# Seven-product feed-forwards: a third output bank, additions first, and all seven products of a pair's first chunk in a row

### Which function is being tuned?

```python
D_MODEL = 1024
SEQ = 512
D_FF = 2816

def swiglu_2(h, w_gu, w_down):
    g, u = jnp.split(h @ w_gu, 2, axis=-1)
    return (jax.nn.silu(g) * u) @ w_down

def sandwich(x, fn, g_pre, g_post, shift, scale, gate, res_w):
    h = modulate_2(rmsnorm_2(x, g_pre), shift, scale)
    y = rmsnorm_2(fn(h), g_post)
    return x + res_w * gate[:, None, :] * y
```

### What does the change do?

Group g = 1 is computed directly, and seven products are used in g = 2 to 9. The outputs of the three feed-forwards rotate over the banks 5, 6 and 2. Bank 2 held S2 and S4 of a group's first chunk; now both chunks form S2 in bank 7, and S4 goes to a buffer in SBUF. TensorE computes the seven products of the first chunk, then five of the second, four whole outputs, the last two products, and four more outputs; before, A22 and S4 of the first chunk came after A11 and S2 of the second, and the first two outputs began with their first halves ahead of the wait for the hidden chunk. The remainders of both S4 move from VectorE to GpSimd (15 a group instead of 13, beside the last). On VectorE, pair_u and pair_v of the first chunk come first, the addition of u to both halves comes before the modulation products, and the sums of the inputs are formed at the end of g = 0, behind its additions, with all modulation products of that group ahead of its second product. Cut to its core, without most index arithmetic:

```diff
...
                     parts={"l0_ffn": X_PARTS, "l0_ffnc": C_PARTS}.get(name), held=name == "l0_ffnc",
-                    outs=(5, 6, 2) if name == "l0_ffn" else (5, 6))
+                    outs=(5, 6) if name == "l0_ffnc" else (5, 6, 2))
...
...
     ITEMS = 18
-    POOL_LOWS = [A11, S3, S1, A12, A22] + [PARTS + k for k in (A11, S3, S1, A12, A22)] + [OUT_Q, OUT_Q + 1, OUT_Q + 2]
-    DVE_LOWS = [S2, S4, PARTS + S2, PARTS + S4]
-    PE_ORDER = [A11, S2, S3, S1, A12, PARTS + A11, PARTS + S2, A22, S4, PARTS + S3, PARTS + S1, PARTS + A12, PARTS + A22, PARTS + S4]
-    SEVEN = NG - 2
+    POOL_LOWS = [A11, S3, S1, A12, A22, PARTS + A11, S4, PARTS + S3, PARTS + S1, PARTS + A12, OUT_Q, OUT_Q + 1, PARTS + A22,
+                 PARTS + S4, OUT_Q + 2]
+    DVE_LOWS = [S2, PARTS + S2]
+    PE_ORDER = [A11, S2, S3, S1, A12, A22, S4] + [PARTS + k for k in (A11, S2, S3, S1, A12, A22, S4)]
+    SLOT_ORDER = PE_ORDER[:12] + [OUT_Q, OUT_Q + 1] + PE_ORDER[12:] + [OUT_Q + 2, OUT_Q + 3]
+    HI_ORDER = [A11, S2, S3, S1, A12, A22, PARTS + A11, S4, PARTS + S2, PARTS + S3, PARTS + S1, PARTS + A12, OUT_Q, OUT_Q + 1,
+                PARTS + A22, PARTS + S4, OUT_Q + 2, OUT_Q + 3]
+    FIRST_SEVEN, LAST_SEVEN = 2, NG - 2
+    SEVEN = LAST_SEVEN - FIRST_SEVEN + 1
     Q_SLOTS = 10
...
...
             return down_sum[:, b, :]
-        if k in (S2, S4):
-            return down_bank(b)
+        if k == S2:
+            return down_bank()
+        if k == S4:
+            return down_last[:]
         return raw_quarter(c + 2 * b, k)
-    def down_bank(b):
-        return ps[:, (2, 7)[b], :]
+    def down_bank():
+        return ps[:, 7, :]
     def item_ready(act, f, c, g, k):
...
         def bank_free(n):
...
-        if g == 1:
+        if g == FIRST_SEVEN:
             pe.wait_ge(in_sums, 8 * f["index"])
...
         one(0, A12)
+        pe.wait_ge(u_c22, 2 * chunks_done(f, g, 0) + 2)
+        one(0, A22)
+        one(0, S4)
         pe.wait_ge(hid_ready, CREDIT + f["m"] + 2 * g + 1)
...
         one(1, S2)
-        pe.wait_ge(u_c22, 2 * chunks_done(f, g, 0) + 2)
-        one(0, A22)
-        one(0, S4)
         one(1, S3)
...
             low_there(pe, f, c, g, OUT_Q + b)
-        for n in range(2):
-            bank_free(n)
-            out_part(n, 0)
         pe.wait_ge(hid_ready, CREDIT + f["m"] + 2 * g + 2)
-        for n in range(2):
-            out_part(n, 1).then_inc(out_ready, 1)
-        for n in range(2, 4):
+        for n in range(4):
             bank_free(n)
...
     def seven_act(act, f, c, g):
+        more = g < LAST_SEVEN
         def ahead(k):
-            if g < SEVEN:
+            if more:
                 item_hi(act, f, c + 6, g + 1, k)
+        down_copy(act, f, g, 1)
+        seven_first_copy(act, f, g, 0)
         for k in (PARTS + S2, PARTS + S3, PARTS + S1):
             item_hi(act, f, c, g, k)
-        seven_first_copy(act, f, g, 0)
-        for k in (PARTS + A12, PARTS + A22, PARTS + S4):
+        seven_silu_first(act, f, g, 0)
+        item_hi(act, f, c, g, PARTS + A12)
+        item_hi(act, f, c, g, OUT_Q)
+        seven_silu_second(act, f, g, 0)
+        seven_first_copy(act, f, g, 1)
+        ffn_hidden_hi(act, f, 2 * g + 1, 0, c, 0)
+        for k in (OUT_Q + 1, PARTS + A22, PARTS + S4, OUT_Q + 2, OUT_Q + 3):
             item_hi(act, f, c, g, k)
-        seven_silu_first(act, f, g, 0)
-        item_hi(act, f, c, g, OUT_Q)
-        seven_first_copy(act, f, g, 1)
-        item_hi(act, f, c, g, OUT_Q + 1)
-        seven_silu_second(act, f, g, 0)
-        item_hi(act, f, c, g, OUT_Q + 2)
-        ffn_hidden_hi(act, f, 2 * g + 1, 0, c, 0)
-        item_hi(act, f, c, g, OUT_Q + 3)
-        if g < SEVEN:
+        if more:
             ahead(A11)
...
             prepare_last_act(act, f, c, 0)
-            prepare_last_act(act, f, c, 1)
         seven_silu_first(act, f, g, 1)
-        if g < SEVEN:
-            down_copy(act, f, g + 1, 1)
+        if more:
             ahead(A12)
...
         else:
+            prepare_last_act(act, f, c, 1)
+        seven_silu_second(act, f, g, 1)
+        if more:
+            ahead(PARTS + A11)
+            ahead(S4)
+        else:
             prepare_last_act(act, f, c, 2)
-        seven_silu_second(act, f, g, 1)
-        if g < SEVEN:
-            ahead(S4)
-            ahead(PARTS + A11)
         ffn_hidden_hi(act, f, 2 * g + 2, 0, c + 6, 0)
-        if g == SEVEN:
+        if not more:
             prepare_last_act(act, f, c, 3)
     def seven_s2(dve, f, c, g, b):
...
         raw_there(dve, c + 2 * b)
-        y = down_bank(b)
+        y = down_bank()
         nc.vector.tensor_tensor(y, y, raw_quarter(c + 2 * b, A11), ALU.subtract).then_inc(down_chain, 1)
     def seven_s4(dve, f, c, g, b):
-        dve.wait_ge(q_low_dve, before_items(f, g, 4) + 2 * b + 1)
-        y = down_bank(b)
-        nc.vector.tensor_tensor(y, raw_quarter(c + 2 * b, A12), y, ALU.subtract).then_inc(down_chain, 1)
+        i = chunks_done(f, g, b)
+        dve.wait_ge(q_low_dve, before_items(f, g, 2) + b + 1)
+        if i >= 1:
+            low_there(dve, f, c, g if b else g - 1, S4 if b else PARTS + S4)
+        nc.vector.tensor_tensor(down_last[:], raw_quarter(c + 2 * b, A12), down_bank(), ALU.subtract).then_inc(down_chain, 1)
     def seven_u(dve, f, g, b):
...
...
+        seven_u(dve, f, g, 0)
+        seven_s2(dve, f, c, g, 1)
+        seven_c22(dve, f, g, 0)
         item_low_dve(dve, f, c, g, PARTS + S2)
         seven_s4(dve, f, c, g, 1)
-        seven_u(dve, f, g, 0)
-        seven_c22(dve, f, g, 0)
-        item_low_dve(dve, f, c, g, PARTS + S4)
+        seven_third(dve, f, g, 0)
         mods(0)
+        seven_hidden(dve, f, g, 0)
         seven_u(dve, f, g, 1)
-        seven_hidden(dve, f, g, 0)
         ffn_hidden_lo(dve, f, 2 * g + 1, 0)
         seven_c22(dve, f, g, 1)
-        if g < SEVEN:
+        mods(1)
+        dve.wait_ge(out_free, f["free0"] + CREDIT + 8 * g)
+        for n in range(3):
+            add(n)
+        if g < LAST_SEVEN:
             seven_s2(dve, f, c + 6, g + 1, 0)
+        add(3)
+        if g < LAST_SEVEN:
             item_low_dve(dve, f, c + 6, g + 1, S2)
             seven_s4(dve, f, c + 6, g + 1, 0)
-        dve.wait_ge(out_free, f["free0"] + CREDIT + 8 * g)
-        for n in range(4):
-            add(n)
+        seven_third(dve, f, g, 1)
+        add(4)
         seven_hidden(dve, f, g, 1)
-        if g < SEVEN:
-            seven_s2(dve, f, c + 6, g + 1, 1)
-            item_low_dve(dve, f, c + 6, g + 1, S4)
-        for n in range(4, KC):
+        for n in range(5, KC):
             add(n)
         ffn_hidden_lo(dve, f, 2 * g + 2, 0)
-        mods(1)
     def down_pool(pool, f, c, g, b):
...
...
-    def seven_pool(pool, f, c, g):
-        down_pool(pool, f, c, g, 0)
-        for k in (A11, S3, S1):
-            item_low_pool(pool, f, c, g, k)
-        down_pool(pool, f, c, g, 1)
-        for k in POOL_LOWS[3:]:
-            item_low_pool(pool, f, c, g, k)
-        item_low_pool(pool, f, c, g, ITEMS - 1)
     def ffn_pool(pool, f, h):
...
         full_pool(pool, f, h, 0)
+        split_lo(pool, c0 + 4)
         full_pool(pool, f, h, 1)
-        split_lo(pool, c0 + 4)
+        split_lo(pool, c0 + 5)
+        split_lo(pool, c0 + 6)
         full_pool(pool, f, h, 2)
+        split_lo(pool, c0 + 7)
         full_pool(pool, f, h, 3)
-        for i in range(5, 8):
+        for i in range(8, 2 + 6 * FIRST_SEVEN):
             split_lo(pool, c0 + i)
-        for g in range(1, SEVEN + 1):
-            seven_pool(pool, f, c0 + 2 + 6 * g, g)
+        for g in range(FIRST_SEVEN, LAST_SEVEN + 1):
+            c = c0 + 2 + 6 * g
+            down_pool(pool, f, c, g, 0)
+            for k in POOL_LOWS[:5]:
+                item_low_pool(pool, f, c, g, k)
+            down_pool(pool, f, c, g, 1)
+            for k in POOL_LOWS[5:]:
+                item_low_pool(pool, f, c, g, k)
+            item_low_pool(pool, f, c, g, ITEMS - 1)
         for i in range(FFN_BLOCKS - RING, FFN_BLOCKS):
...
         def step(c, d, group):
             g, gd = group[:2]
-            if f["index"] > 0 and g > 0:
+            if f["index"] > 0 and g >= FIRST_SEVEN:
                 seven_act(act, f, c, g)
                 return
-            if f["index"] > 0:
+            if f["index"] > 0 and g == FIRST_SEVEN - 1:
                 split_hi(act, c + RING)
...
                 split_hi(act, c + RING + 1)
-                ffn_hidden_hi(act, f, 1, 0, None, 0)
-                item_hi(act, f, c + 6, 1, A11)
+                ffn_hidden_hi(act, f, 2 * g + 1, 0, c, 0)
+                down_copy(act, f, g + 1, 0)
                 in_sums_act(act, f)
-                down_copy(act, f, 1, 0)
-                for k in (S2, S3, S1):
-                    item_hi(act, f, c + 6, 1, k)
                 ffn_silu(act, f, c + 2, 0, 0)
-                down_copy(act, f, 1, 1)
-                for k in (A12, A22):
-                    item_hi(act, f, c + 6, 1, k)
```

(81 more changed lines are left out.)

### What does the profiler show before the change?

The page is one execution under the profiler, slowest core; times in us unless marked ns, Lnnn a source line. Parts: engine busy times, 40 slices in busy tenths (PEclk is TensorE's granted clock), DMA queues, the critical chain, the costliest instruction groups (busy, mean ns, idle before and its releaser), DMA issues. The chain is left out here.

```text
span 3051.4 us, 45625 instructions
## 1 busy us (share of the span) xinstructions
PE 2763.3 (91%) x17672; PEld 2453.7 (80%) x17672; DVE 1832.1 (60%) x3055; ACT 1257.7 (41%) x2315; POOL 1509.9 (49%) x982
## 2 busy tenths in 40 slices
PE   8989999999999999787889778889989999788888
PEld 6778888889998998677778677778877788677787
DVE  5787766776767784764566655565554423644444
ACT  3276432324453673333333333333455733333332
POOL 1333544445564333655664565565424444565563
PEclk7999999999999999898999899999999999999999
DMA  5324554435754222233343233343323222122221
GB/s 231 98 45 163 196 197 154 158 124 174 256 203 136 50 50 104 101 126 111 119 138 111 90 127 129 124 138 111 113 60 105 83 98 82 56 84 75 78 90 63
DMA packets 103923, 362.47 MB, mean 119 GB/s; under 512 B 12449, under 2 KB 14625, under 8 KB 102305
## 3 DMA queue, kind: packets, MB, share of 16 engines
q1 hardware_dynamic: 103714, 359.63, 35.1%
HBM read 338.61 MB, written 2.10 MB: 112 GB/s over the span
## 5 line engine op out<-in xcount | busy, mean ns | idle before, releaser
L333 POOL TENSOR_TENSOR w_lo<-raw,w_hi 128x1024 fp32r<-128x1024 f32 x259 | 655.9, 2538 | 680.7 <-ACT w_hi L327 623.3
L1159 POOL TENSOR_TENSOR w_lo<-raw,w_hi 128x512 fp32r<-128x512 f32 x261 | 347.7, 1336 | 301.2 <-ACT w_hi L1143 297.9
L327 ACT ACTIVATE w_hi<-raw 128x1024 fp32r<-128x1024 f32 x267 | 279.1, 1055 | 429.6 <-PE ps L356 387.2
L356 PE MATMUL ps<-ffn_hi,w_hi 128*128 128x512 f32 (+1 forms) x844 | 320.2, 379 | 136.9 <-DVE y L1452 92.9
L356 PE MATMUL ps<-h_hi,w_hi 128*128 128x512 f32 (+1 forms) x1096 | 363.2, 346 | 9.1 <-DVE h_lo L632 4.4
L356 PE MATMUL ps<-h_lo,w_hi 128*128 128x512 f32 (+1 forms) x1096 | 357.2, 341 | 0.0
L356 PE MATMUL ps<-h_hi,w_lo 128*128 128x512 f32 (+1 forms) x1096 | 357.1, 341 | 0.0
L356 PE MATMUL ps<-n_hi,w_hi 128*128 128x256 f32 (+1 forms) x880 | 304.8, 346 | 18.5 <-DVE n_lo L890 9.5
L356 PE MATMUL ps<-ffn_lo,w_hi 128*128 128x512 f32 (+1 forms) x844 | 313.2, 371 | 0.0
L356 PE MATMUL ps<-ffn_hi,w_lo 128*128 128x512 f32 (+1 forms) x844 | 311.9, 369 | 0.0
L356 PEld LDWEIGHTS ps<-ffn_hi,w_hi 128*128 128x128 f32 x844 | 167.3, 198 | 179.5 <-DVE y L1452 109.9
(11 more groups left out here) (393 smaller groups left out, 7369.7 us busy)
## 6 DMA issues: line engine op xcount, KB each, us to landing
raw<-w_stream SPq DMA_DIRECT2D x441, 512.0 KB, 3.4
modraw<-mod_stream SPq DMA_DIRECT2D x102, 512.0 KB, 5.2
mod_extra<-mod_stream SPq DMA_DIRECT2D x74, 512.0 KB, 5.3
mod_pair<-mod_first SPq DMA_DIRECT2D x7, 1024.0 KB, 12.5
l_qs<-l_q_hi SPq DMA_DIRECT2D x32, 128.0 KB, 2.3
l_qs<-l_q_lo SPq DMA_DIRECT2D x32, 128.0 KB, 2.3
l_qs<-l_q_hi SPq DMA_DIRECT2D x16, 192.0 KB, 2.9
l_qs<-l_q_lo SPq DMA_DIRECT2D x16, 192.0 KB, 3.5
```

Source lines behind the costliest of these rows:

```text
L327: nc.scalar.activation(w_hi[:, c % RING, :], raw[:, c % RING, :], ACT.Copy).then_inc(hi_ready, 1)
L333: nc.gpsimd.tensor_tensor(w_lo[:, c % RING, :], raw[:, c % RING, :], w_hi[:, c % RING, :].bitcast(F32), ALU.subtract).then_inc(lo_ready, 1)
L356: mm = nc.tensor.matmul(out, w[a], x[b][:, off:off + n], start=first and i == 0, stop=last and i == 2)
L1159: ins = nc.gpsimd.tensor_tensor(lo, item_raw(c, k), hi.bitcast(F32), ALU.subtract)
```

### How long did it take before?

| | before |
|---|---|
| median of 3 runs | 3055.93 us |
| profiled execution, its own time | 3053.14 us |
| its span | 3051.4 us |
| PE busy, share of the span | 2763.3 us, 91% |
| DVE busy | 1832.1 us, 60% |
| ACT busy | 1257.7 us, 41% |
| POOL busy | 1509.9 us, 49% |
| mean granted TensorE clock | 0.964 |
| granted clock, 1310 to 1345 us | 0.95 |
| granted clock, 1345 to 1380 us | 0.90 |
| granted clock, 1415 to 1450 us | 0.84 |
| POOL remainder of half a block (L1159), mean of 261 | 1336 ns |

### What was expected?

TensorE, not running dense, was taken to set the time. From 3056 us, 120 us of waits and 25 us of clock came off and 5 us for direct groups was added: 2916 us, 8 in 10 between 2860 and 2985.

### Faster or slower?

Faster: a run takes 3.6% less time than it did.

The median went from 3054.82 us (four runs) to 2943.94 us (four runs, 2942.74 to 2948.14). The ratio is 0.9639, with a 95% interval of 0.9623 to 0.9656. The profiled execution's span fell from 3051.4 to 2942.2 us.

The account below looks back on a forecast made before the run.

Parts of the forecast that it names:

- Where TensorE is bound: In seven-product groups: TensorE sets the time, its matmuls need 31.0 us, and the 9.4 us between are waits and lower clock.
- The 40.4 us a group: First feed-forward before the change: its nine groups were read as taking 40.4 us each, against 31.0 us of matmuls.
- Waits for a bank and for pair_u: TensorE's waits for an output bank (123.7 us) and pair_u (41.8 us): about 85 of 165.5 us expected to go.
- the third bank: Output banks: a third lets TensorE run three outputs, 4.1 us, before it needs an addition; no separate saving given.
- The first groups: Three first groups: additions stand behind forming the input sums; moving the sums behind them was to save 35 of 38.1 us.
- The clock: Over 27 groups: fewer gaps keep the clock up, returning 25 of the 89 us lost without a listed wait.
- the 5 us for the three direct groups: Three groups become direct ones, costing 1.6 us each more than seven products, 5 us in all.
- its longer queue: GpSimd's late S4 remainder, with the row of seven, adds 7 us in 24 groups, 168 us: 3084 us; slower overall 0.05.

### Why was the prediction right in its direction and 28 us too low?

**The main cause of the gain is the order of VectorE's additions.** Before the change, the first addition of a group stood behind weight sums that waited for ScalarE, and the fifth behind a hidden chunk that waited for SiLU, so TensorE stood still for 2.8 and 3.7 us a group. With that order alone put back into the changed kernel, it took 3025.2 us instead of 2943.9, 81 of the 111 us. With the third output bank alone taken away it took 2972.1 us (28 us, of which 1.4 in the third feed-forward); with the row of seven products alone broken up, 2992.0 us (48 us). The parts overlap: with order and bank both undone it took 3075.2 us, 131 us more and over the kernel before. In the third feed-forward, which gave 80 us, order and bank together account for 62; the other 17.5 us stand beside two listed waits that are gone there, 11.4 us in its first group and 3.6 us for GpSimd's remainders of whole blocks.

**Where TensorE is bound.** The prediction said that TensorE sets the time and that what a group takes beyond the 31.0 us of its matmuls is waits and a lowered clock. That held: in the third feed-forward, which has no modulation work, groups now take 31.1 us instead of 38.9, at a granted clock of 1.00 instead of 0.93, and the feed-forward went from 396.3 to 316.6 us. The 40.4 us a group that it read for the first feed-forward, and used for all 27 groups, is off: the two halves of a group are not equally long, and from one group to the next it is 41.3 us there, 41.1 in the second and 38.9 in the third. Above 31.0 us that makes 255 us for the 27 groups against its 254, the same by luck.

**Waits for a bank and for pair_u: the step that failed.** Before the change TensorE waited 123.7 us for an output bank and 41.8 us for pair_u, a sum that VectorE forms. The prediction expected 85 of these 165.5 us to go. What is left is 106.4 + 6.0 us, so 53 went. The waits for pair_u fell from 41.8 to 6.0 us, and those for a bank vanished in the third feed-forward; in the other two they rose from 82.4 to 106.4 us. The prediction did see modulation work ahead of the first addition. It left out that this work needs two loads, and that moving the work ahead of the additions did not move their issue. VectorE sat idle for 6.3 us a group, in order, while finished outputs waited behind it. With those loads issued two weight blocks earlier, and nothing else changed, the kernel took 2822.7 us: the late loads cost 121 us, more than all that the change gained. With the work put behind the additions and the loads left alone it took 2837.3 us.

It also named another cause for the gain: it counted on the third bank to shorten the waits for an addition and gave the new order of the additions no term at all. The measured prices are 28 us for the bank and 81 us for the order.

**The first groups.** In the first group of each feed-forward TensorE waited, 38.1 us in all, for additions that stood behind the forming of the input sums. The prediction expected 35 us from putting the sums behind the additions. Those waits fell to 6.9 us, but two new ones of 2.8 us appeared in the direct second group: 26 us net. Waits for GpSimd's remainders of whole blocks, which the prediction did not name, fell by another 7 us, from 11.1 to 3.9.

**The clock.** It counted 25 us back. The 111 us measured, less 53, 26 and 7 us of listed waits and with the 5 us for the three direct groups added, leave 30 us, which is the clock and whatever no row lists. Worked out in the same way for each feed-forward, 26 of them lie in the third, where the clock rose from 0.93 to 1.00; in the other two it fell, from 0.94 and 0.95 to 0.89 and 0.88, and the mean over the whole span stayed (0.964 before, 0.963 after). No run isolates the 5 us.

**Why the total was still near.** The two groups of waits came out 32 and 9 us short of the prediction. The 7 us that it did not name and 5 us more for the clock made up a part; that the total missed by only 28 us is to that extent luck.

**GpSimd.** The prediction's fear that its longer queue, with S4's remainder late in it, would hold TensorE did not come true: in the third feed-forward, between 2690 and 2880 us, it was busy for 155.2 of 190 us and TensorE never waited. With the loads early it was busy for 196.6 of 230 us in the first, with the clock at 1.00.

**How one gap costs twice.** Ahead of the 6.81 us wait, matmuls of 512 columns start 0.226 us apart; behind it they start 0.43 us apart, which is 1.2 GHz instead of 2.4:

```profile
1373.67 0.63 PE L357 MATMUL ps<-ffn_lo,w_hi 128*128 128x512 f32 x1
1374.10 0.63 PE L357 MATMUL ps<-ffn_hi,w_lo 128*128 128x512 f32 x1
```

The fast spacing is back at 1379.00 us; until then 6 matmuls of 512 columns and 15 of 256 take 5.9 us, 2.8 us more than at 0.226 and 0.12 us each. The group lasts 40.7 us, about 31.0 + 6.8 + 2.8. With the loads early, the 16 waits went from 106.4 to 9.2 us and those in the direct second groups rose by 8, so that 89 us fewer of listed waits gave 121 us of time. The Trainium skill, in "TensorE: Matmul & The Clock Gate", Part 1, states the spacing of matmuls at 1.2 and 2.4 GHz: for 512 columns 426.7 ns at the slow speed, with which this trace agrees (0.43 us). For the fast one it gives 215.7 ns, and here 0.226 us is measured, which decides for this kernel.

### What carries over to other kernels?

When work is moved forward in an engine's order, move the issue of its loads with it: an engine that runs in order stops at a late load, and everything behind it, here the additions that free PSUM banks, stops as well. Compare each load's issue with its new first use before counting the gain, and look at what stands ahead of a load in its queue. Another bank shortens such a wait by one output's time (1.34 us here). Undone alone in the changed kernel, the bank cost 28 us; the order, which puts the additions that free the banks ahead of work that waits for ScalarE, cost 81 us.

### What did the hardware show beyond that?

In the changed kernel, the same modulation product on VectorE (L417, two operands in SBUF) took 1.23 us at 1356.83 us, with GpSimd idle, and 2.05 us at 1369.24 us, where it overlaps two operations of GpSimd, which themselves took 2.12 and 2.24 us instead of 1.29. A copy of 128x2 elements behind it took 1.10 us instead of 0.17; it ended within 0.1 us of GpSimd's second operation. VectorE's product and copy with GpSimd idle, and then GpSimd's two operations:

```profile
1356.83 1.23 DVE L417 CUSTOM_DVE_ANT_0 dump<-modraw 128x1024 f32<-128x1024 f32 x1
...
1358.10 0.17 DVE L471 COPY modv_l<-mod_acc 128x2 f32<-128x2 f32 x1
```

```profile
1368.09 2.12 POOL L1505 TENSOR_TENSOR raw<-raw 128x512 f32<-128x512 f32 x1
1370.17 2.24 POOL L1169 TENSOR_TENSOR spare_lo<-raw,spare_hi 128x512 fp32r<-128x512 f32 x1
```

The Trainium skill, in "SBUF — State Buffer", section "SBUF: two separate sides", states that a VectorE operation with two inputs in SBUF and a GpSimd operation that reads SBUF exclude each other for a whole instruction. The stretched products agree with that; no run here tests it by itself. Why the copy, which has one input, was stretched as well, no run here shows.
